# Context of a hybrid backbone layer read, projected and tapped once for both scan directions; k's columns of w_in loaded first

**Trace summary.** The page is one execution under the profiler, slowest core; times in us unless marked ns, Lnnn a source line. Parts: engine busy times, 40 slices in busy tenths (PEclk is TensorE's granted clock), DMA queues, the critical chain, the costliest instruction groups (busy, mean ns, idle before and its releaser), DMA issues.

```text
span 1250.5 us, 21337 instructions; the slowest of 8 cores (1229.7 to 1250.5 us)
## 1 busy us (share of the span) xinstructions
PE 1062.8 (85%) x6497; PEld 538.8 (43%) x6497; DVE 851.1 (68%) x1992; ACT 626.7 (50%) x1188; POOL 636.3 (51%) x598
## 2 busy tenths in 40 slices
PE   4578978999899999983347777799999999999995
PEld 0144535445454444432234444344444444444442
DVE  0047765776848777767758886488888888856757
ACT  0057544443435565663658998655666666510000
POOL 1168247007003878774824775655555555435554
PEclk9879888898988999995558998899999999999998
DMA  8969975525100101013223774255664565233342
GB/s 231 219 195 240 219 266 194 194 68 179 59 1 10 43 35 39 30 47 123 68 63 114 173 212 149 94 75 68 79 81 61 68 84 61 48 111 113 101 135 84
DMA packets 105407, 138.63 MB, mean 111 GB/s; under 512 B 50128, under 2 KB 57680, under 8 KB 105296
## 3 DMA queue, kind: packets, MB, share of 16 engines
q1 hardware_dynamic: 52832, 113.56, 27.7%
q0 software_dynamic: 50448, 23.06, 15.4%
q10 hardware_dynamic: 2016, 0.67, 0.3%
HBM read 137.24 MB, written 23.07 MB: 128 GB/s over the span
## 4 chain that ended last, share of the span: by engine, by line
PE 60%; ACT 10%; DVE 10%; issue 8%; DMA 4%; POOL 3%; SPq 3%; DVEq 0%; ACTq 0%; POOLq 0%
PE pball L872 23%; PE pball L914 11%; PE pball L697 7%; PE pball L626 4%; PE pball L635 4%; PE pball L704 3%; ACT s_arena L1163 3%; DMA s_arena<-ctxrT 3%; ACT s_arena L1145 1%; SPq L402 1%; PE pball L839 1%; DVE s_arena L1373 1%; ACT s_arena L1125 1%; DVE s_arena L1371 1%; DVE s_arena L1387 1%
## 5 line engine op out<-in xcount | busy, mean ns | idle before, releaser
L872 PE MATMUL pball<-s_arena 128*128 128x512 bf16 x1344 | 293.5, 382 | 1.8 <-ACT s_arena L1163 1.8
L872 PEld LDWEIGHTS pball<-s_arena 128*128 128x128 bf16 x1344 | 132.1, 98 | 162.3 <-issue 5.9
L1776 POOL TENSOR_SCALAR s_arena<-s_arena,s_mod 128x512 bf16<-128x512 f32 (+1 forms) x144 | 111.7, 789 | 150.1 <-PE pball L635 73.0
L914 PE MATMUL pball<-s_arena 128*128 128x512 bf16 x672 | 145.4, 379 | 0.0
L1201 ACT ACTIVATE s_xt<-pball,s_fcb,s_fcw 128x512 f32<-128x512 f32 x112 | 87.1, 781 | 74.5 <-PE pball L872 74.5
L1885 POOL TENSOR_TENSOR s_arena<-s_xt 128x512 bf16<-128x512 f32 x56 | 71.3, 1273 | 92.6 <-ACT s_xt L1192 89.1
L697 PE MATMUL pball<-s_arena 128*128 128x512 bf16 x512 | 118.3, 383 | 0.0
L626 PE MATMUL pball<-s_arena 128*128 128x512 bf16 (+1 forms) x448 | 114.1, 404 | 0.0
L1688 DVE SCALAR_TENSOR_TENSOR s_xt<-pball,s_fcw,s_xt 128x504 f32<-128x504 f32 x112 | 82.6, 739 | 46.0 <-ACT s_xt L1201 45.1
L635 PE MATMUL pball<-s_arena 128*128 128x512 bf16 x416 | 104.7, 397 | 0.0
L914 PEld LDWEIGHTS pball<-s_arena 128*128 128x128 bf16 x672 | 65.7, 98 | 78.8
(11 more groups left out here) (259 smaller groups left out, 2141.0 us busy)
## 6 DMA issues: line engine op xcount, KB each, us to landing
s_arena<-xoT SPq DMA_DIRECT2D x12, 2048.0 KB, 10.9
s_arena<-w_up POOLq DMA_DIRECT2D x42, 256.0 KB, 5.3
s_arena<-w_ada SPq DMA_DIRECT2D x4, 2048.0 KB, 25.2
s_arena<-w_ada SPq DMA_DIRECT2D x32, 256.0 KB, 4.6
s_arena<-xT SPq DMA_DIRECT2D x4, 2048.0 KB, 10.2
s_xt<-x SPq DMA_DIRECT2D x16, 512.0 KB, 4.8
x1s<-s_arena SPq DMA_DIRECT2D x16, 512.0 KB, 2.9
s_arena<-x1s SPq DMA_DIRECT2D x16, 512.0 KB, 4.0
```

Of the source, the lines that this page charges most:

```text
L872: mm = pe.matmul(PB[2 * ((u + 3) % 4) + w], lhsT=w_up[fc % NWU][:, w, k, :], rhs=h2T[:, k, g * 512:(g + 1) * 512], start=(k == 0), stop=(k ...
L914: mm = pe.matmul(PB[b + hlf], lhsT=gT[fc][:, i * 128:(i + 1) * 128], rhs=w_dn[fc][:, hlf * 512:(hlf + 1) * 512], start=(fc == 0), stop=(fc ...
L1776: ins = pool.tensor_scalar(out=hTs[sl % 2][:, k, g * W:(g + 1) * W], in0=xin[:, k, :], scalar1=mod[:, 8 + k, vec:vec + 1], scalar2=mod[:, ...
```

**Starting point.**

| | before |
|---|---|
| time, median of 3 runs | 1245.73 us (1244.88 to 1247.59) |
| the profiled execution's own time | 1252.12 us |
| its span, slowest core (core 3) | 1250.5 us |
| spans of the 8 cores | 1229.7 to 1250.5 us |
| mean granted TensorE clock of core 3 | 0.920 |
| busy, share of the span: PE / DVE / ACT / POOL | 85% / 68% / 50% / 51% |
| HBM read / written | 137.24 / 23.07 MB |

**Computes.**

```python
hc = ctx * (1 + csc1) + csh1
pc_m = jnp.einsum('bld,dn->bln', hc, w_in[l][:, 2 * GMLP_W:])
_, _, ctx_state = mlstm_branch(pc_m, *mparams, zero_state(B))
...
def mlstm_branch(pm, conv_w, conv_b, b_i, b_f, state):
    qk = jax.nn.silu(dwconv3(pm[..., :2 * MLSTM_W], conv_w, conv_b, axis=1))
    q, k = qk[..., :MLSTM_W], qk[..., MLSTM_W:]
    vm = pm[..., 2 * MLSTM_W:3 * MLSTM_W]
    ...
    h, state = mlstm_chunkwise(both_dirs(heads(q)), both_dirs(heads(k)) * (MLSTM_DH ** -0.5),
                               both_dirs(heads(vm)), dir_gates(log_i), dir_gates(log_f), state)
# in the chunk step of mlstm_chunkwise, g = b_last - b + li:
    m_new = jnp.maximum(b_last + m, g.max(-1))
    w_k = jnp.exp(g - m_new[..., None])
    C = w_old[..., None, None] * C + jnp.einsum('bhs,bhsd,bhse->bhde', w_k, kc, vc)
    n = w_old[..., None] * n + jnp.einsum('bhs,bhsd->bhd', w_k, kc)
```

**Modification.** Slot 1 as a pass of its own goes: the context is loaded, modulated, projected, tapped and transposed once, and only its gates (4 gate tiles instead of 2, `R_NT`), its weighted k and its state products are made twice. The backward direction uses `triU` for its sums where the forward one uses `triL`. The group numbers shift by one. The load of w_in's k and v columns is cut in two, all of k's first, with a semaphore for each; SyncE's loads of x now wait for k's columns alone.

```diff
--- before.py
+++ after.py
@@ -29,27 +29,29 @@
 SL_NT = [2, 2, 16, 16, 16, 16]
 SL_VEC = [1, 1, 0, 0, 0, 0]
 OWN = 5
-GROUPS = [(0, 0), (1, 0)] + [(sl, g) for sl in (2, 3, 4, 5) for g in range(4)]
-NG = 14
+GROUPS = [(0, 0)] + [(sl, g) for sl in (2, 3, 4, 5) for g in range(4)]
...
-BLOCKS = [(0, 0, 1), (1, 0, 1), (2, 0, 1), (2, 1, 1), (2, 2, 1), (2, 3, 1), (3, 0, 4), (4, 0, 4)]
+BLOCKS = [(0, 0, 1), (2, 0, 1), (2, 1, 1), (2, 2, 1), (2, 3, 1), (3, 0, 4), (4, 0, 4)]
...
+R_NT = [4] + B_NT[1:]
+KW0 = [0] + [GT0[n] + 2 for n in range(1, NG + 1)]
...
-M3 = {n: range(5 * (n - 3), min(5 * (n - 2), NM3)) for n in range(3, 13)}
-M3_MM = {(5, 3): 0, (7, 0): 1, (8, 0): 2, (9, 3): 3, (11, 0): 4, (13, 0): 5}
-LOADS = {3: (6, 7), 4: (8, 9), 5: (10, 11), 6: (12, 13), 7: (14, 15), 10: (16, 17)}
+M3 = {n: range(5 * (n - 2), min(5 * (n - 1), NM3)) for n in range(2, 12)}
+M3_MM = {(4, 3): 0, (6, 0): 1, (7, 0): 2, (8, 3): 3, (10, 0): 4, (12, 0): 5}
+LOADS = {2: (5, 6), 3: (7, 8), 4: (9, 10), 5: (11, 12), 6: (13, 14), 9: (15, 16)}
...
         def load_group(n):
             sl, g = GROUPS[n]
             W = GT[n] * 128
-            if n >= 3:
+            if n >= 2:
                 sp.wait_ge(s_mdl, n - 1)
-            sp.dma_start(out=xg[(n - 1) % 2][:, :, 0:W], in_=xs_d[sl][:, g * W:(g + 1) * W].rearrange("(k p) n -> p k n", p=128)).then_inc(s_xg[(n - 1) % 2], 16)
-
-        for n in range(2):
-            sp.dma_start(out=xg[0][:, :, n * CTX:(n + 1) * CTX], in_=xs_d[n].rearrange("(k p) n -> p k n", p=128)).then_inc(s_xc, 16)
+            sp.dma_start(out=xg[n % 2][:, :, 0:W], in_=xs_d[sl][:, g * W:(g + 1) * W].rearrange("(k p) n -> p k n", p=128)).then_inc(s_xg[n % 2], 16)
+
+        sp.dma_start(out=xg[0][:, :, 0:CTX], in_=xs_d[0].rearrange("(k p) n -> p k n", p=128)).then_inc(s_xc, 16)
         sp.wait_ge(s_kvw, 128)
...
             pe.wait_ge(s_mdl, B_LAST[b] + 1)
-            for i in range(B_NT[b]):
-                c0 = (4 * g0 + i) * 128
+            for i in range(R_NT[b]):
+                c0 = (i % 2 if b == 0 else 4 * g0 + i) * 128
                 for k in range(8):
-                    mm = pe.matmul(PB[7][:, 32 + i * 8:40 + i * 8], lhsT=hTs[sl % 2][:, k, c0:c0 + 128], rhs=wgb[:, sl, k, :], start=(k == 0), stop=(k == 7))
+                    mm = pe.matmul(PB[7][:, 32 + i * 8:40 + i * 8], lhsT=hTs[sl % 2][:, k, c0:c0 + 128], rhs=wgb[:, i // 2 if b == 0 else sl, k, :], start=(k == 0), stop=(k == 7))
             mm.then_inc(s_eps, 1)
...
+            if b == 0:
+
+                pe.matmul(PB[7][:, 160:168], lhsT=triL, rhs=g_nf[:, 0:2, :], start=True, stop=False)
+                pe.matmul(PB[7][:, 160:164], lhsT=ones, rhs=g_nf[:, 1:2, :], start=False, stop=True)
+                pe.matmul(PB[7][:, 168:176], lhsT=triU, rhs=g_nf[:, 2:4, :], start=True, stop=False)
+                pe.matmul(PB[7][:, 172:176], lhsT=ones, rhs=g_nf[:, 2:3, :], start=False, stop=True).then_inc(s_gD, 1)
+                return
...
             q, c0 = GT0[n] + t, (GT[n] * g + t) * 128
+            if q == 0:
+                pe.wait_ge(s_vw, 128)
             if q >= 2:
...
             p = GP0[n] + j
             pe.wait_ge(s_ksl, 4 * n + 4)
             if p:
-                pe.wait_ge(s_kw, 2 * p)
+                pe.wait_ge(s_kw, 2 * p + 2)
...
         def state_mm(n):
-            pe.wait_ge(s_kw, GT0[n] + GT[n])
-            for hp in range(2):
-                if n:
-                    pe.wait_ge(s_stt, 2 * (n - 1) + hp + 1)
-                for h in (2 * hp, 2 * hp + 1):
-                    for t in range(GT[n]):
-                        mm = pe.matmul(PB[5 + hp][:, (h % 2) * 256:(h % 2) * 256 + 129], lhsT=kw[(GT0[n] + t) % 4][:, h, :], rhs=vx[(GT0[n] + t) % NVX][:, h, :], start=(t == 0), stop=(t == GT[n] - 1))
-                mm.then_inc(s_st, 1)
+            for d in range(2 if n == 0 else 1):
+                pe.wait_ge(s_kw, KW0[n] + 2 * d + GT[n])
+                for hp in range(2):
+                    if n:
+                        pe.wait_ge(s_stt, 2 * n + hp + 1)
+                    elif d:
+                        pe.wait_ge(s_stt, hp + 1)
+                    for h in (2 * hp, 2 * hp + 1):
+                        for t in range(GT[n]):
+                            mm = pe.matmul(PB[5 + hp][:, (h % 2) * 256:(h % 2) * 256 + 129], lhsT=kw[(KW0[n] + 2 * d + t) % 4][:, h, :], rhs=vx[(GT0[n] + t) % NVX][:, h, :], start=(t == 0), stop=(t == GT[n] - 1))
+                    mm.then_inc(s_st, 1)
...
         def slot_weights(b):
-            nt = B_NT[b]
+            nt = R_NT[b]
             act.wait_ge(s_gg, b + 1)
 
             if b >= 2:
                 n = B_LAST[b - 2]
-                act.wait_ge(s_kw, GT0[n] + GT[n])
-                act.wait_ge(s_stt, 2 * n + 2)
+                act.wait_ge(s_kw, KW0[n + 1])
+                act.wait_ge(s_stt, 2 * n + 4)
             ins = act.activation(out=g_w[b % 2][:, 0:nt, :], in_=g_lis[b % 2][:, 0:nt, :], func=AF.Exp)
-            if b >= 2:
+            if b >= 1:
                 ins = act.activation(out=g_dec[b % 2], in_=m_dec, func=AF.Exp)
             ins.then_inc(s_gw, 1)
...
-            dve.wait_ge(V.sem, V.n)
-            dve.reduce_max(out=m_part, in_=g_li[:, 0:nt, :].rearrange("p a b -> p b a"), axis=AX.X)
+            for gs, lo, hi in ((0, 0, 2), (1, 2, 4)) if b == 0 else ((sl, 0, nt),):
+                dve.tensor_tensor(out=g_li[:, lo:hi, :], in0=G3[:, lo:hi, 0:4], in1=gbs[:, gs * 8:gs * 8 + 4].unsqueeze(1).to_broadcast([128, hi - lo, 4]), op=ALU.add)
+                V.inc(dve.tensor_tensor(out=g_nf[:, lo:hi, :], in0=G3[:, lo:hi, 4:8], in1=gbs[:, gs * 8 + 4:gs * 8 + 8].unsqueeze(1).to_broadcast([128, hi - lo, 4]), op=ALU.add))
+            dve.wait_ge(V.sem, V.n)
+            if b == 0:
+                for d in range(2):
+                    dve.reduce_max(out=m_part8[:, 4 * d:4 * d + 4], in_=g_li[:, 2 * d:2 * d + 2, :].rearrange("p a b -> p b a"), axis=AX.X)
+            else:
+                dve.reduce_max(out=m_part, in_=g_li[:, 0:nt, :].rearrange("p a b -> p b a"), axis=AX.X)
             dve.tensor_scalar(out=g_rl[:, 0:nt, :], in0=g_nf[:, 0:nt, :], scalar1=-1.0, scalar2=0.0, op0=ALU.mult, op1=ALU.max)
             dve.scalar_tensor_tensor(out=g_nf[:, 0:nt, :], in0=g_nf[:, 0:nt, :], scalar=-1.0, in1=g_nf[:, 0:nt, :], op0=ALU.mult, op1=ALU.max).then_inc(s_gin, 1)
...
-            if b < 2:
-                V.inc(dve.tensor_copy(out=m, in_=PB[7][:, 228:232]))
+            if b == 0:
+                V.inc(dve.tensor_copy(out=m_run, in_=PB[7][:, 228:232]))
+                V.inc(dve.tensor_copy(out=m_ctx, in_=PB[7][:, 232:236]))
+                dve.wait_ge(V.sem, V.n)
+                dve.tensor_tensor(out=g_li[:, 0:2, :], in0=g_li[:, 0:2, :], in1=m_run.unsqueeze(1).to_broadcast([128, 2, 4]), op=ALU.subtract)
+                dve.tensor_tensor(out=g_li[:, 2:4, :], in0=g_li[:, 2:4, :], in1=m_ctx.unsqueeze(1).to_broadcast([128, 2, 4]), op=ALU.subtract).then_inc(s_gg, 1)
+                return
             else:
...
         def k_weight(n, j):
             sl, g = GROUPS[n]
@@ -1380,41 +1410,16 @@
             dve.wait_ge(s_ktt, GP0[n] + j + 1)
             if j == 0:
                 dve.wait_ge(s_gw, b + 1)
+            if n == 0:
+                for r in range(4):
+                    dve.tensor_tensor(out=kw[r], in0=PB4b[:, (r % 2) * 512:(r % 2) * 512 + 512].rearrange("p (a b) -> p a b", a=4),
+                                      in1=g_w[0][:, r, :].unsqueeze(2).to_broadcast([128, 4, 128]), op=ALU.mult).then_inc(s_kw, 1)
+                return
             for t in (2 * j, 2 * j + 1):
-                q = GT0[n] + t
-                if q >= 4:
-                    dve.wait_ge(s_st, 2 * max(m for m in range(NG) if GT0[m] <= q - 4) + 2)
+                q = KW0[n] + t
+                dve.wait_ge(s_st, 2 * max(m for m in range(NG) if KW0[m] <= q - 4) + 4)
                 dve.tensor_tensor(out=kw[q % 4], in0=PB4b[:, (t % 2) * 512:(t % 2) * 512 + 512].rearrange("p (a b) -> p a b", a=4),
                                   in1=g_w[b % 2][:, (g - BLOCKS[b][1]) * GT[n] + t, :].unsqueeze(2).to_broadcast([128, 4, 128]), op=ALU.mult).then_inc(s_kw, 1)
-
-        def state_add(n):
-            sl, g = GROUPS[n]
-            if n == 1:
-                dve.wait_ge(V.sem, V.n)
-            for hp in range(2):
-                dve.wait_ge(s_st, 2 * n + hp + 1)
-                if n:
-                    dve.wait_ge(s_stt, 2 * (n - 1) + hp + 1)
-                for h in (2 * hp, 2 * hp + 1):
-                    P = PB[5 + hp][:, (h % 2) * 256:(h % 2) * 256 + 129]
-                    if sl < 2:
-                        ins = dve.tensor_copy(out=S[:, h, :], in_=P)
-                    else:
-                        ins = dve.scalar_tensor_tensor(out=S[:, h, :], in0=S[:, h, :], scalar=g_dec[BLOCK_OF[n] % 2][:, h:h + 1] if g == BLOCKS[BLOCK_OF[n]][1] else 1.0, in1=P, op0=ALU.mult, op1=ALU.add)
-                ins.then_inc(s_stt, 1)
-            if n in G_LAST:
```

(121 more changed lines are left out.)

**Outcome.** Change in run time: -0.47%.

The changed kernel took 1239.07 us against 1244.98 us (medians beside each other on the same chips); the ratio is 0.9953, 95% interval 0.9938 to 0.9969, so 5.9 us (3.9 to 7.7) are gone, where 8.7 us were forecast. The profiled execution took 1237.88 us.

A forecast was written before the change was run, and what follows sets the result against it. Transfers were taken to set the pace in the first 170 us; 4.4 us (start) plus 4 us (removed pass), 8.4 rounded to 8.7, gave 1245.7 - 8.7 = 1237.0 us, 8 times in 10 between 1229 and 1243.

The forecast's parts named there:

- The start: First modulation, at 61.73 us before: shifts by the gap between the two context copies' landings, 4.4 us.
- That chain: Slot 2 may be written only when slot 0's k and v are made, at 77.91 us.
- The removed pass: TensorE loses up to 16 us of context work; most turns into waiting, a quarter, 4 us, is counted as gain.
- the rounding: The sum of 4.4 + 4 = 8.4 us was rounded to 8.7 us for the shorter context modulation.
- One megabyte less: Removed context reads: 1 MB at 226 GB/s is 4.6 us, the same transfer as the start's shift, not added.
- k's columns first: In w_in's load: x loads start earlier and v's columns come later; no size of its own.
- The way to the other side: Late v columns start slot 2 some 8 us later, doubled work loads VectorE's chain: 1249 us; chance of slower 0.04.

The follow-up runs named there:

- An attempt to take the wait away: Changed kernel with VectorE copying the first direction's context state ahead of the taps of the last k head of slot 2's first group; 0.9946 of before.

**Why the prediction held in direction and range, and where it was mis-sized.**

**The outcome and its cause.** The kernel got 5.9 us faster (ratio 0.9953), because the second context pass left TensorE's path: at the first taps of slot 2 (the first long segment behind the context) the changed kernel was 14.0 us ahead (98.6 us before, 84.6 after, medians of the cores). It is only 5.9 us because most of the lead was turned into waiting for transfers. It was still 10.3 us at 153 us and 0.3 us four heads later, behind VectorE's wait for a row of w_ada. That wait was 0.2 to 9.1 us long before and 12.4 to 14.2 us after, and ended at nearly the same time: the row was issued 9.6 us sooner and landed only 0.8 us sooner. What held it up was the rest of w_in, 16 transfers issued in one burst by GpSimd. (Before, the row needed 16.2 us from issue to landing, as it was issued nearer to the end of the burst's transfers.) With these transfers spread over eight groups, in both kernels, the row landed 12.9 us after its issue instead of 25.7, and the same change was worth 11.9 us (0.9933 against 1.0029).

**The start, 4.4 us forecast.** The step was that the start moves by the gap between the landings of the two context copies, and everything behind it with the start. The modulation of the context moved by 5.9 us (60.7 to 54.8, medians of the cores), more than that. Slot 2's modulation, which all later loads hang on, moved only 2.5 us (76.3 to 73.8). Two other pairs of kernels, which differ only in the later issue of the rest of w_in, had 7.8 and 5.9 us at these two points, so 4.4 us lies inside what was measured at slot 2. What the step had wrong is that the context's shift reaches slot 2 whole: in all three pairs 1.8 to 3.5 us of it were lost on the way. GpSimd writes slot 2 over the context's buffer and had to wait for TensorE to read that, 15.5 us on the profiled core. With the context put in the other buffer the kernel was 8.2 us faster still (0.9887 against 0.9953). That chain was named in the prediction, at 77.91 us, and its consequence was not drawn.

**The removed pass, 16 us, a quarter kept.** The reasoning was right: TensorE gains up to a pass (14.0 us measured, 16.7 and 17.1 us in the two other pairs) and most of it turns into waiting, as the DMA engines are full at that point (share 1.03 to 1.05 from 120 to 160 us in both kernels). What was mis-sized is what is left, the quarter of 4 us on top of the 4.4: behind the wait the median core had 0.3 us left of both together, and 2.9 us at the end of the slots. The quarter was not worked out from a row, so that the range held is in part luck. The prediction spoke of waits for x and for w_ada rows alike; what ended last was the row of w_ada, queued behind two loads of x and beside 16 transfers of w_in from another engine. The two terms together, 8.7 us with the rounding, stand against 5.9 measured.

**One megabyte less.** Not adding it to the shift of the start was right: with k and v in one load again, so that only the shared pass acts, the context's modulation came 4.0 us sooner than before (60.7 to 56.7), near the 4.4 and the 4.6 us and not near their sum. Nor did the megabyte come back later as earlier transfers: the DMA engines were busy 54% between 60 and 80 us (79% before), at 158 GB/s instead of 213, while full `xg` buffers waited for GpSimd.

**k's columns first.** The prediction had x's loads earlier and v's columns later. Both came: x was issued at 53.40 us instead of 59.38, and TensorE waited 1.85 us for v's columns. The net is small: with k and v in one load the slots ran as in the changed kernel (last head at 355.4 and 355.8 us); the time was 0.9971 of before against 0.9953, with overlapping intervals. So the shared pass carries most of the gain, and whether the split carries up to 2 us is open. Executions of the same code differ by as much: four traces that are the same up to slot 2's first taps have them at 81.7 to 84.6 us.

**The way to the other side, 1249 us.** It did not come. On the profiled core TensorE waited 1.85 us for v's columns (0.2 to 3.4 us over the 8 cores), and not 8. The doubled state products cost TensorE a wait of 6.12 us for VectorE's copy of the first direction's state, where the kernel before had one of 5.18 us for VectorE a little later. Between slot 2's first and third group the lead fell from 14.0 to 10.3 us, and by 3.5 us also where the rest of w_in was spread, so the new work took some 3.5 us; this is read from where the loss stands, and no run takes the new work away. An attempt to take the wait away only cut it to 4.30 us and left the time at 0.9946, so what it costs in the end is not settled.

**The row beside the burst.** The Trainium skill, "DMA: Bandwidth & Descriptors", section "Issuing engines are not separate DMA queues", states that transfers from the scalar, sync and gpsimd engines run on the same 16 DMA engines and interleave. The traces agree: the row that SyncE issued at 140.75 us, with GpSimd's burst under way, landed 25.2 us later on the profiled core, and 12.8 us after its issue where the burst was spread.

**Left open.** The slots of the median core end 2.9 us earlier and its span is 4.7 us shorter (1238.6 to 1233.9, one execution each), the timed slowest core gains 5.9 us. Cores differ by 5 to 21 us within one execution, and no run here resolves the difference.

**What to carry to other kernels.**

When a pass is taken out of a stage, ask what every later load waits for, a buffer that becomes free or the compute that was removed; only a shift of that releaser moves the transfers. Here a lead over a saturated DMA stage lasted until a small, urgent transfer stood beside a burst, so look for the burst and for that transfer. Where both kernels waited about equally long at a burst, the lead survived it (12.3 us ahead of the late burst, 10.1 us behind it). A change can be worth twice as much beside another: here the spread of w_in cost the kernel before 0.3% and raised the change's worth from 0.5% to nearly 1%. One trace of each kernel is little to size a step of 2 or 3 us by, even with the median of eight cores.

**What the runs showed of the hardware.**

A 256 KB row took 4.6 us from issue to landing in the median of the kernel before. Behind two loads of x in its own queue it took 12.6 to 13.2 us (medians of the cores, in the four kernels without the burst at that place), and 25.7 us in the changed kernel with the 16 transfers of w_in's other columns under way and the DMA engines at a share of 1.03 to 1.05. Then VectorE waited 13.76 us for it, and 20.34 us for another row where the burst lay later. The later burst was no cheaper than the early one: moved by four groups it made the kernel before 0.64% slower and took the changed kernel's whole gain.
